# Stick-breaking sums as one-pass products with a high and a low part of the softplus, two heads' columns side by side, sums one unit lower

## The chip, the cores and the metric

One core of one Trainium2 chip runs the whole program. The metric is the device time of one execution in microseconds. Three runs of the kernel before took 2954.62 to 2955.89 us, median 2955.03 us.

## The reference, cut to what matters

Two networks run one after the other on 256 tokens of width 2048. The second one has two layers, and each layer has four mixers of eight heads (head width 64). The change touches one of them, stick-breaking attention, and nothing that feeds it:

```python
def stick_breaking_attention(q, k, v):      # z = q.k / 8, s < t
    z = jnp.einsum('bhqd,bhkd->bhqk', qi, k) * SCALE
    log_1mb = jnp.where(causal, jax.nn.log_sigmoid(-z), 0.0)      # minus the softplus of z
    after = lax.cumsum(log_1mb, axis=3, reverse=True) - log_1mb
    log_a = jnp.where(causal, jax.nn.log_sigmoid(z) + after, NEG)
    return jnp.einsum('bhqk,bhkd->bhqd', jnp.exp(log_a), v)
```

With W the softplus of z, the weight of key s for query t is exp(z - (sum of W over the keys s to t-1)). The kernel makes these sums as a matrix product: keys lie in the partitions, and a triangle of ones (`low`) is multiplied with W. A second block of 128 keys adds its whole sum to the first block by a square of ones (`tri[:, P:2P]`).

## The kernel before, in words

Nearly all the work is projections. A projection is cut into units: one unit is 256 rows of a weight matrix by 512 columns (512 KB). For each unit SyncE loads the weights (`w_raw`), ScalarE rounds them to a high part (L403, `w_hi`), VectorE subtracts to get the low part (L410, `w_lo`), and TensorE does 12 products of 512 columns: eight with the high part (L550 in this stage), four with the low part (L521). There are four weight slots, so ScalarE and VectorE prepare unit p+4 once unit p has been multiplied (ScalarE waits for `w_used`, VectorE for ScalarE).

Every engine runs its instructions in the order in which they are written. The order is written by hand: in the stage `rest{l}` of layer l (0 or 1), which has 96 units in 12 column blocks of 8, each engine's code has a dictionary from a position (the unit after which a step comes) to steps of the mixers. At position p TensorE has issued unit p, ScalarE has issued its part for unit p+4 and VectorE its part for unit p+4, each followed by the steps of position p. In the last unit of each column block (7, 15, ..., 55, 63) ScalarE also empties the two accumulators (L574, L577) before its part of the weights.

Stick-breaking attention takes positions 45 to 67. Its eight heads go through in four pieces q of two heads. Here is the way of one piece (positions for piece 0; piece 2 is 12 later):

- TensorE makes scores, L1553 and L1555 (45, `pe_stick_z`); VectorE scales and masks them into stZ, L1598, and forms -|z| in stW, L1600 (45);
- ScalarE takes Exp, L1630 (46), and Ln, L1635 (47); VectorE adds max(z, 0), L1606 (48, `softplus`), which makes W;
- TensorE makes the sums, L1566 to L1568 (50, `pe_stick_r`), with plain float32 operands; TensorE waits there for the softplus (`st_sp`);
- VectorE subtracts the sums from z, L1612 (50, `weights`); ScalarE takes Exp, L1640 (51); TensorE multiplies with the values, L1577 and L1578 (55, `pe_stick_v`).

Piece 1 has its sums at 52, piece 2 at 62, piece 3 at 64. The same positions carry steps of the head norms of another mixer: on ScalarE a square root after unit 60 (L2032, `act_heads`), on VectorE `dve_heads(l, 2, step)`: step 4 at 61 (L2037 to L2041, five small instructions), step 5 at 62 (L2047), step 6 at 63 (L2053).

A float32 product appears in the trace as two records per instruction of the program, a product of float32r operands as one.

Of the kernel before, what the change touches and what calls it, by code (L numbers as in the profile page):

```python
# [45 lines left out]
def program(nc, a):  # L46
    ctx = ExitStack()
    with ctx:
        def sem(name):
            return ctx.enter_context(nc.semaphore(name))  # L50
# [7 lines left out]
        def at(name, shape, off, dt=F32):  # L58
            return nc.alloc_sbuf_tensor_at(name, [P] + list(shape), dt, offset=off)
# [61 lines left out]
        junk1 = at("junk1", [TB, D], SCR)  # L121
        stZ = at("stZ", [4, 384], SCR)
        stW = at("stW", [4, 384], SCR + 6144)

        ident = new("ident", [P])
        causal = new("causal", [TB, SEQ])
        dilated = new("dilated", [TB, SEQ])
        tri = new("tri", [2 * P])
        low = new("low", [P])
        strictT = new("strictT", [384])  # L130
        cs2 = new("cs2", [2, TB, 32])
        inv = new("inv", [96])
        gcols = new("gcols", [len(GAINS), KT])
        hgain = new("hgain", [2, 2, 3, 64])
        fbias = new("fbias", [2, TB, 8])
# [111 lines left out]
        st_exp = sem("st_exp")  # L247
        st_ln = sem("st_ln")
        st_sp = sem("st_sp")
        st_r = sem("st_r")  # L250
        st_d = sem("st_d")
        st_a = sem("st_a")
# [1145 lines left out]
        def flat(ap):  # L1398
            return ap.rearrange("p a n -> p (a n)")
# [139 lines left out]

        def piece(q):  # L1540
            p = 2 * (q % 2)
            return q // 2, p, stZ[:, p:p + 2], stW[:, p:p + 2], (q // 2) * 256 + p * 64

        def pe_stick_z(pe, l, q):
            g, p, _, _, _ = piece(q)
# [12 lines left out]

        def pe_stick_r(pe, l, q):
            g, p, Z, W, _ = piece(q)  # L1560
            pe.wait_ge(st_sp, 4 * l + q + 1)
            if q >= 1:
                pe.wait_ge(st_d, 4 * l + q)
            for hh in range(2):

                nc.tensor.matmul(ps[:, 2 + hh, 0:256], low[:], W[:, hh, 0:256], start=True, stop=False)  # L1566
                nc.tensor.matmul(ps[:, 2 + hh, 128:256], tri[:, P:2 * P], W[:, hh, 256:384], start=False, stop=True)
                mm = nc.tensor.matmul(ps[:, 2 + hh, 256:384], low[:], W[:, hh, 256:384], start=True, stop=True)  # L1568
            mm.then_inc(st_r, 1)

        def pe_stick_v(pe, l, q):
            g, p, Z, W, c0 = piece(q)
            pe.wait_ge(st_a, 4 * l + q + 1)
            for hh in range(2):
                v = [proj(2, 1)[:, kb, c0 + hh * 64:c0 + (hh + 1) * 64] for kb in range(2)]
                o = ps[64 * hh:64 * hh + 64, 4 + p]
                nc.tensor.matmul(o[:, 0:SEQ], v[0], Z[:, hh, 0:SEQ], start=True, stop=False)  # L1577
                mm = nc.tensor.matmul(o[:, P:SEQ], v[1], Z[:, hh, SEQ:384], start=False, stop=True)  # L1578
            mm.then_inc(st_o, 1)


        def pe_stick(pe, l, pos_):
            steps = {45: [(pe_stick_z, 0), (pe_stick_z, 1)], 50: [(pe_stick_r, 0)], 52: [(pe_stick_r, 1)],
                     55: [(pe_stick_v, 0), (pe_stick_v, 1)], 57: [(pe_stick_z, 2), (pe_stick_z, 3)],
                     62: [(pe_stick_r, 2)], 64: [(pe_stick_r, 3)], 67: [(pe_stick_v, 2), (pe_stick_v, 3)]}
            if pos_ == 45:
                pe.wait_ge(o_done, stages[f"m{l}"][7]["group"] + 1)
            if pos_ == 55:
                pe.wait_ge(row_free[1], in_rest(l, 9))
            for step, q in steps.get(pos_, []):  # L1590
                step(pe, l, q)

        def dve_stick(dve, l, pos_):
            def scores(q):
                g, p, Z, W, _ = piece(q)
                dve.wait_ge(st_z, 4 * l + q + 1)
                m = strictT[:].rearrange("p (o n) -> p o n", o=1).broadcast_to([P, 2, 384])
                vlink(nc.vector.scalar_tensor_tensor(out=Z, in0=ps[:, 4 + p:6 + p, 0:384], scalar=0.125, in1=m,  # L1598
                                                     op0=ALU.mult, op1=ALU.add))
                nc.vector.scalar_tensor_tensor(out=W, in0=Z, scalar=-1.0, in1=Z, op0=ALU.mult,  # L1600
                                               op1=ALU.min).then_inc(st_neg, 1)

            def softplus(q):
                g, p, Z, W, _ = piece(q)
                dve.wait_ge(st_ln, 4 * l + q + 1)
                nc.vector.scalar_tensor_tensor(out=W, in0=Z, scalar=0.0, in1=W, op0=ALU.max,  # L1606
                                               op1=ALU.add).then_inc(st_sp, 1)

            def weights(q):
                g, p, Z, W, _ = piece(q)  # L1610
                dve.wait_ge(st_r, 4 * l + q + 1)
                nc.vector.tensor_tensor(Z, Z, ps[:, 2:4, 0:384], ALU.subtract).then_inc(st_d, 1)  # L1612

            def out(q):
                g, p, Z, W, c0 = piece(q)
                dve.wait_ge(st_o, 4 * l + q + 1)
                nc.vector.tensor_copy(out_home(1)[:, q], ps[:, 4 + p, 0:SEQ]).then_inc(y_st, 1)

            steps = {45: [(scores, 0)], 46: [(scores, 1)], 48: [(softplus, 0)], 49: [(softplus, 1)], 50: [(weights, 0)],
                     52: [(weights, 1)], 55: [(out, 0), (out, 1)], 57: [(scores, 2)], 58: [(scores, 3)],  # L1620
                     60: [(softplus, 2)], 61: [(softplus, 3)], 62: [(weights, 2)], 64: [(weights, 3)],
                     67: [(out, 2), (out, 3)]}
            for step, q in steps.get(pos_, []):
                step(q)

        def act_stick(act, l, pos_):
# [5 lines left out]
            def logs(q):  # L1632
                g, p, Z, W, _ = piece(q)
                act.wait_ge(st_exp, 4 * l + q + 1)
                nc.scalar.activation(W, W, ACT.Ln, bias=1.0).then_inc(st_ln, 1)  # L1635

            def weights(q):
                g, p, Z, W, _ = piece(q)
                act.wait_ge(st_d, 4 * l + q + 1)
                nc.scalar.activation(Z, Z, ACT.Exp).then_inc(st_a, 1)  # L1640

            steps = {46: [(power, 0)], 47: [(power, 1), (logs, 0)], 48: [(logs, 1)], 51: [(weights, 0)], 53: [(weights, 1)],
                     58: [(power, 2)], 59: [(power, 3), (logs, 2)], 60: [(logs, 3)], 63: [(weights, 2)],
                     65: [(weights, 3)]}
            for step, q in steps.get(pos_, []):
                step(q)

# [774 lines left out]
        def _(dve):  # L2422
# [39 lines left out]
            def xo_ffn(l):  # L2462
                dve_add_out(dve, f"xo{l}", f"ffn{l}")
                owed["dve"] += dve_norm_steps(dve, f"ffn{l}")
                dve_ffn(dve, l)

            xo_ffn(0)

            def xattn1():
# [26 lines left out]
            for l in range(2):  # L2496
# [11 lines left out]

                def in_rest_dve(pos_):
                    steps = {1: (1, 2), 2: (1, 3), 4: (1, 4), 5: (1, 5), 6: (1, 6), 7: (1, 7), 8: (1, 8),  # L2510
                             51: (2, 0), 54: (2, 1), 57: (2, 2), 58: (2, 3), 61: (2, 4), 62: (2, 5), 63: (2, 6),
                             65: (2, 7), 67: (2, 8)}
                    dve_mixers(dve, l, pos_)
                    dve_stick(dve, l, pos_)
                    if pos_ in steps:
                        dve_heads(dve, l, *steps[pos_])
# [81 lines left out]
```

## Time and profile before

| | us |
|---|---|
| median of 3 runs | 2955.03 |
| the profiled execution | 2954.37 |
| its span, first to last instruction | 2952.6 |
| TensorE busy in the span | 2943.2 |
| VectorE busy | 2019.8 |
| ScalarE busy | 1459.5 |

A row of a timeline reads: start in us from the span's start, duration in us, engine, line of the kernel, instruction, what it writes and reads, the tile's partitions by elements, and how many instructions were merged; in brackets the engine's idle time before it and what ended it. PE is TensorE, PEld its weight loads (they overlap its products), DVE VectorE, ACT ScalarE. Products are pipelined: the distance between two starts is the cost of one, its duration is longer.

### The profile page before, as it was taken

To read this page: it belongs to the slowest core of one execution; us is meant where nothing else is said; L and a number is where in the kernel's file an instruction comes from. 1 tells how busy PE (TensorE), PEld (TensorE's weight loads), DVE (VectorE), ACT (ScalarE), POOL (GpSimd) and SP (SyncE) were. 2 spreads that over 40 slices of the span, in tenths; PEclk is the share of its full clock that TensorE was granted. 3 is DMA by queue.
4 is the path that set the end of the run, shared out by engine and by line. 5 is a ranking of instruction groups with operands and counts; after the bars stand their busy time and mean duration, and the time that the engine had idled before them with its cause. 6 is when DMAs were issued, how large, how long until landed. Compare 5 with 4: busy or idle time off the path is not lost.

```text
span 2952.6 us, 38103 instructions
## 1 busy us (share of the span) xinstructions
PE 2943.2 (100%) x13686; PEld 2421.3 (82%) x13686; DVE 2019.8 (68%) x2680; ACT 1459.5 (49%) x1822; POOL 289.9 (10%) x265
## 2 busy tenths in 40 slices
PE   9999999999999999999999999999999999999999
PEld 7888888888888778888888888888878888888887
DVE  6666766766557868667667665667787677777764
ACT  6554444444445554554444444455555545465553
POOL 0110000000005331100000000003400000420000
PEclk9999999999999999999999999999999999999999
DMA  7766666666666546666666666666555556655555
GB/s 266 232 183 194 189 196 192 192 192 197 194 194 188 159 137 194 199 190 192 194 195 192 192 192 194 187 198 200 158 170 157 164 181 185 190 154 168 158 164 171
DMA packets 281234, 549.44 MB, mean 186 GB/s; under 512 B 16928, under 2 KB 19760, under 8 KB 280720
## 3 DMA queue, kind: packets, MB, share of 16 engines
q1 hardware_dynamic: 276928, 531.45, 59.4%
q0 software_dynamic: 4176, 16.26, 1.6%
q8 instruction: 82, 1.34, 0.2%
q14 instruction: 48, 0.39, 0.0%
HBM read 540.82 MB, written 6.82 MB: 185 GB/s over the span
## 4 chain that ended last, share of the span: by engine, by line
PE 98%; DVE 1%; DMA 0%; ACT 0%; issue 0%; SPq 0%; DVEq 0%; ACTq 0%
PE ps L494 24%; PE ps L1018 22%; PE ps L550 15%; PE ps L502 12%; PE ps L1025 11%; PE ps L521 8%; PE ps L1171 1%; PE ps L1238 1%; PE ps L1271 1%; PE ps L1146 0%; PE ps L828 0%; PE ps L769 0%; PE ps L1299 0%; DMA w_raw<-xattn_w_kv 0%; DVE ps L873 0%; PE ps L1566 0%
## 5 line engine op out<-in xcount | busy, mean ns | idle before, releaser
L410 DVE TENSOR_TENSOR w_lo<-w_raw,w_hi 128x1024 fp32r<-128x1024 f32 x1008 | 1251.6, 1246 | 847.5 <-ACT w_hi L403 837.9
L403 ACT ACTIVATE w_hi<-w_raw 128x1024 fp32r<-128x1024 f32 x1008 | 1065.8, 1059 | 1355.3 <-PE ps L502 549.4
L1018 PE MATMUL ps<-w_hi,actT_hi 128*128 128x512 f32 x1408 | 548.1, 389 | 0.0
L1018 PE MATMUL ps<-w_hi,actT_lo 128*128 128x512 f32 x1408 | 547.8, 389 | 0.0
L550 PE MATMUL ps<-w_hi,actT_hi 128*128 128x512 f32 x960 | 387.0, 403 | 0.0
L1025 PE MATMUL ps<-w_lo,actT_hi 128*128 128x512 f32 x1408 | 376.3, 389 | 0.0
L550 PE MATMUL ps<-w_hi,actT_lo 128*128 128x512 f32 x960 | 374.8, 390 | 0.0
L494 PE MATMUL ps<-w_hi,hidT_hi 128*128 128x512 f32 x864 | 318.9, 390 | 0.8 <-DVE hidT_hi L1327 0.8
L1025 PEld LDWEIGHTS ps<-w_lo,actT_hi 128*128 128x128 f32 x1408 | 264.3, 188 | 54.9
L1018 PEld LDWEIGHTS ps<-w_hi,actT_hi 128*128 128x128 f32 x1408 | 264.3, 188 | 54.8
L1018 PEld LDWEIGHTS ps<-w_hi,actT_lo 128*128 128x128 f32 x1408 | 264.3, 188 | 54.8
L494 PE MATMUL ps<-w_hi,hidT_lo 128*128 128x512 f32 x736 | 286.3, 389 | 0.0
L521 PE MATMUL ps<-w_lo,actT_hi 128*128 128x512 f32 x960 | 261.9, 389 | 0.0
L550 PEld LDWEIGHTS ps<-w_hi,actT_hi 128*128 128x128 f32 x960 | 180.3, 188 | 46.0 <-issue 5.3
L502 PE MATMUL ps<-w_lo,hidT_hi 128*128 128x512 f32 x800 | 213.9, 389 | 0.0
L521 PEld LDWEIGHTS ps<-w_lo,actT_hi 128*128 128x128 f32 x960 | 180.2, 188 | 38.2
L550 PEld LDWEIGHTS ps<-w_hi,actT_lo 128*128 128x128 f32 x960 | 180.5, 188 | 35.0 <-issue 0.7
L494 PEld LDWEIGHTS ps<-w_hi,hidT_hi 128*128 128x128 f32 x864 | 161.8, 188 | 34.3 <-issue 1.1
L502 PEld LDWEIGHTS ps<-w_lo,hidT_hi 128*128 128x128 f32 x800 | 150.2, 188 | 31.2
L962 POOL COPY x<-sg 128x1024 f32 (+1 forms) x14 | 27.2, 1945 | 1403.2 <-DVE sg L942 1368.1
L1076 DVE STREAM_TRANSPOSE ps<-hid 32x256 f32<-32x256 f32 x352 | 160.5, 456 | 6.4
L494 PEld LDWEIGHTS ps<-w_hi,hidT_lo 128*128 128x128 f32 x736 | 138.2, 188 | 28.6
(311 smaller groups left out, 3165.2 us busy)
## 6 DMA issues: line engine op xcount, KB each, us to landing
w_raw<-ffn_w_in SPq DMA_DIRECT2D x352, 512.0 KB, 4.3
w_raw<-w_in SPq DMA_DIRECT2D x256, 512.0 KB, 3.7
w_raw<-ffn_w_out SPq DMA_DIRECT2D x176, 512.0 KB, 4.6
w_raw<-w_out SPq DMA_DIRECT2D x64, 512.0 KB, 4.1
w_raw<-attn_w_in SPq DMA_DIRECT2D x48, 512.0 KB, 3.9
w_raw<-xattn_w_kv SPq DMA_DIRECT2D x32, 512.0 KB, 7.0
w_raw<-attn_w_out SPq DMA_DIRECT2D x32, 512.0 KB, 3.8
w_raw<-xattn_w_q SPq DMA_DIRECT2D x16, 512.0 KB, 3.8
```

The costliest lines, as they stand in the source:

```text
L403: nc.scalar.activation(w_hi[:, v % NS], w_raw[:, v % NS], ACT.Copy).then_inc(w_hi_done, 1)
L410: nc.vector.tensor_tensor(w_lo[:, v % NS], w_raw[:, v % NS], w_hi[:, v % NS].bitcast(F32), ALU.subtract).then_inc(w_lo_done, 1)
L494: nc.tensor.matmul(ps[:, 2 * half + tb, 0:li.width], lhs(ks[kk], tb), w_hi[:, s, c:c + li.width], start=(j == 0 and kk == 0 and part == 0) ...
L502: mm = nc.tensor.matmul(ps[:, 2 * half + tb, 0:li.width], hi(ks[kk], tb), w_lo[:, s, c:c + li.width], start=False, stop=(j == li.units - 1 ...
L521: mm = nc.tensor.matmul(ps[:, 2 * half + tb], hi(k, tb), w_lo[:, s, kk * CB:(kk + 1) * CB], start=False, stop=(k == KT - 1))
L550: nc.tensor.matmul(ps[:, 2 * half + tb], lhs(k, tb), w_hi[:, s, kk * CB:(kk + 1) * CB], start=(k == 0 and part == 0), stop=False)
L1018: nc.tensor.matmul(ps[:, 2 * b + tb], lhs[:, k, tb * P:(tb + 1) * P], w_hi[:, s, kk * CB:(kk + 1) * CB], start=(k == 0 and part == 0), sto ...
L1025: mm = nc.tensor.matmul(ps[:, 2 * b + tb], actT_hi[:, k, tb * P:(tb + 1) * P], w_lo[:, s, kk * CB:(kk + 1) * CB], start=False, stop=(k == ...
L1076: ins = nc.vector.transpose(ps[32 * f:32 * f + 32, 4:6].rearrange("p b (k h t) -> p h (b k) t", k=2, h=TB) [:, :, :, 32 * a:32 * a + 32], ...
L1171: mm = nc.tensor.matmul(o, un["q"][h], un["k"][h], start=un["row"] is None, stop=un["row"] is None or h >= 2)
L1238: mm = nc.tensor.transpose(ps[:, psum + t // 4, (t % 4) * P:(t % 4 + 1) * P], S(n)[:, SLOT[h], kb * P:(kb + 1) * P], ident[:])
L1271: mm = nc.tensor.matmul(out, un["v"](h, kb), pt[:, kb:2, kb * 4 + h, :], start=(kb == 0), stop=(kb == 1))
```

## The change

The softplus W is split into a high part, rounded to float32r by ScalarE (`high_part`), and the rest, by VectorE (`low_part`, written over W). The sums are then products of float32r operands, once with the high and once with the low part, with float32r copies of the triangle and the square of ones that VectorE makes once. The columns of two heads lie side by side, so that one product has 512 columns, one adds the second key block's sums (256 columns, into two runs of 128), one has 256. TensorE waits for the low part (`st_lo`) instead of the softplus. The mask and scale of the scores become two instructions, of 512 and 256 columns. The sums and all after them come one position lower down in the order: sums at 51, 53, 63, 65; Exp of ScalarE at 52, 54, 64, 66; the high parts at 49, 50, 61, 62, the low parts at 50, 51, 62, 63; the subtraction of the sums at 51, 53, 63, 65. Steps 6 and 7 of `dve_heads` go from 63 and 65 to 64 and 66. Two constants (`low`, `inv`) move in memory, into regions that are used later for other things.

```diff
--- before.py
+++ after.py
@@ -121,15 +121,19 @@
         junk1 = at("junk1", [TB, D], SCR)
         stZ = at("stZ", [4, 384], SCR)
         stW = at("stW", [4, 384], SCR + 6144)
+        stW_lo = at("stW_lo", [4, 384], SCR + 6144, F32R)
+        stW_hi = [at("stW_hi0", [768], SCR + 12288, F32R), at("stW_hi1", [768], SG + 4096, F32R)]
 
         ident = new("ident", [P])
         causal = new("causal", [TB, SEQ])
         dilated = new("dilated", [TB, SEQ])
         tri = new("tri", [2 * P])
-        low = new("low", [P])
+        low = at("low", [P], U + 57344)
+        low_r = new("low_r", [P], F32R)
+        ones_r = new("ones_r", [P], F32R)
         strictT = new("strictT", [384])
         cs2 = new("cs2", [2, TB, 32])
-        inv = new("inv", [96])
+        inv = at("inv", [96], U + 26624)
         gcols = new("gcols", [len(GAINS), KT])
         hgain = new("hgain", [2, 2, 3, 64])
         fbias = new("fbias", [2, TB, 8])
@@ -247,6 +251,9 @@
         st_exp = sem("st_exp")
         st_ln = sem("st_ln")
         st_sp = sem("st_sp")
+        st_hi = sem("st_hi")
+        st_lo = sem("st_lo")
+        sums_r = sem("sums_r")
         st_r = sem("st_r")
         st_d = sem("st_d")
         st_a = sem("st_a")
@@ -1539,7 +1546,11 @@
 
         def piece(q):
             p = 2 * (q % 2)
-            return q // 2, p, stZ[:, p:p + 2], stW[:, p:p + 2], (q // 2) * 256 + p * 64
+            return q // 2, p, flat(stZ[:, p:p + 2]), flat(stW[:, p:p + 2]), (q // 2) * 256 + p * 64
+
+        def heads_of(t, lo, n):
+
+            return t[:, lo:lo + 2 * n].rearrange("p (h n) -> p h n", h=2)
 
         def pe_stick_z(pe, l, q):
             g, p, _, _, _ = piece(q)
@@ -1558,14 +1569,17 @@
 
         def pe_stick_r(pe, l, q):
             g, p, Z, W, _ = piece(q)
-            pe.wait_ge(st_sp, 4 * l + q + 1)
+            pe.wait_ge(st_lo, 4 * l + q + 1)
+            if q == 0:
+                pe.wait_ge(sums_r, 1)
             if q >= 1:
                 pe.wait_ge(st_d, 4 * l + q)
-            for hh in range(2):
-
-                nc.tensor.matmul(ps[:, 2 + hh, 0:256], low[:], W[:, hh, 0:256], start=True, stop=False)
-                nc.tensor.matmul(ps[:, 2 + hh, 128:256], tri[:, P:2 * P], W[:, hh, 256:384], start=False, stop=True)
-                mm = nc.tensor.matmul(ps[:, 2 + hh, 256:384], low[:], W[:, hh, 256:384], start=True, stop=True)
+            for part, w in enumerate((stW_hi[q % 2], flat(stW_lo[:, p:p + 2]))):
+
+                nc.tensor.matmul(ps[:, 2], low_r[:], w[:, 0:512], start=(part == 0), stop=False)
+                nc.tensor.matmul(heads_of(ps[:, 2], 0, 256)[:, :, P:SEQ], ones_r[:], heads_of(w, 512, 128), start=False,
+                                 stop=(part == 1))
+                mm = nc.tensor.matmul(ps[:, 3, 0:256], low_r[:], w[:, 512:768], start=(part == 0), stop=(part == 1))
             mm.then_inc(st_r, 1)
 
         def pe_stick_v(pe, l, q):
@@ -1574,15 +1588,15 @@
             for hh in range(2):
                 v = [proj(2, 1)[:, kb, c0 + hh * 64:c0 + (hh + 1) * 64] for kb in range(2)]
                 o = ps[64 * hh:64 * hh + 64, 4 + p]
-                nc.tensor.matmul(o[:, 0:SEQ], v[0], Z[:, hh, 0:SEQ], start=True, stop=False)
-                mm = nc.tensor.matmul(o[:, P:SEQ], v[1], Z[:, hh, SEQ:384], start=False, stop=True)
+                nc.tensor.matmul(o[:, 0:SEQ], v[0], Z[:, hh * SEQ:(hh + 1) * SEQ], start=True, stop=False)
+                mm = nc.tensor.matmul(o[:, P:SEQ], v[1], Z[:, 512 + hh * P:512 + (hh + 1) * P], start=False, stop=True)
             mm.then_inc(st_o, 1)
 
 
         def pe_stick(pe, l, pos_):
-            steps = {45: [(pe_stick_z, 0), (pe_stick_z, 1)], 50: [(pe_stick_r, 0)], 52: [(pe_stick_r, 1)],
+            steps = {45: [(pe_stick_z, 0), (pe_stick_z, 1)], 51: [(pe_stick_r, 0)], 53: [(pe_stick_r, 1)],
                      55: [(pe_stick_v, 0), (pe_stick_v, 1)], 57: [(pe_stick_z, 2), (pe_stick_z, 3)],
-                     62: [(pe_stick_r, 2)], 64: [(pe_stick_r, 3)], 67: [(pe_stick_v, 2), (pe_stick_v, 3)]}
+                     63: [(pe_stick_r, 2)], 65: [(pe_stick_r, 3)], 67: [(pe_stick_v, 2), (pe_stick_v, 3)]}
             if pos_ == 45:
                 pe.wait_ge(o_done, stages[f"m{l}"][7]["group"] + 1)
             if pos_ == 55:
@@ -1594,9 +1608,10 @@
             def scores(q):
                 g, p, Z, W, _ = piece(q)
                 dve.wait_ge(st_z, 4 * l + q + 1)
-                m = strictT[:].rearrange("p (o n) -> p o n", o=1).broadcast_to([P, 2, 384])
-                vlink(nc.vector.scalar_tensor_tensor(out=Z, in0=ps[:, 4 + p:6 + p, 0:384], scalar=0.125, in1=m,
-                                                     op0=ALU.mult, op1=ALU.add))
+                for lo, n, mark in ((0, SEQ, vmark), (SEQ, P, vlink)):
+                    m = strictT[:, lo:lo + n].rearrange("p (o n) -> p o n", o=1).broadcast_to([P, 2, n])
+                    mark(nc.vector.scalar_tensor_tensor(out=heads_of(Z, 2 * lo, n), in0=ps[:, 4 + p:6 + p, lo:lo + n],
+                                                        scalar=0.125, in1=m, op0=ALU.mult, op1=ALU.add))
                 nc.vector.scalar_tensor_tensor(out=W, in0=Z, scalar=-1.0, in1=Z, op0=ALU.mult,
                                                op1=ALU.min).then_inc(st_neg, 1)
 
@@ -1606,19 +1621,25 @@
                 nc.vector.scalar_tensor_tensor(out=W, in0=Z, scalar=0.0, in1=W, op0=ALU.max,
                                                op1=ALU.add).then_inc(st_sp, 1)
 
+            def low_part(q):
+                g, p, Z, W, _ = piece(q)
+                dve.wait_ge(st_hi, 4 * l + q + 1)
+                nc.vector.tensor_tensor(flat(stW_lo[:, p:p + 2]), W, stW_hi[q % 2][:].bitcast(F32),
+                                        ALU.subtract).then_inc(st_lo, 1)
+
             def weights(q):
                 g, p, Z, W, _ = piece(q)
                 dve.wait_ge(st_r, 4 * l + q + 1)
-                nc.vector.tensor_tensor(Z, Z, ps[:, 2:4, 0:384], ALU.subtract).then_inc(st_d, 1)
+                nc.vector.tensor_tensor(Z, Z, flat(ps[:, 2:4])[:, 0:768], ALU.subtract).then_inc(st_d, 1)
 
             def out(q):
                 g, p, Z, W, c0 = piece(q)
                 dve.wait_ge(st_o, 4 * l + q + 1)
                 nc.vector.tensor_copy(out_home(1)[:, q], ps[:, 4 + p, 0:SEQ]).then_inc(y_st, 1)
 
-            steps = {45: [(scores, 0)], 46: [(scores, 1)], 48: [(softplus, 0)], 49: [(softplus, 1)], 50: [(weights, 0)],
-                     52: [(weights, 1)], 55: [(out, 0), (out, 1)], 57: [(scores, 2)], 58: [(scores, 3)],
-                     60: [(softplus, 2)], 61: [(softplus, 3)], 62: [(weights, 2)], 64: [(weights, 3)],
+            steps = {45: [(scores, 0)], 46: [(scores, 1)], 48: [(softplus, 0)], 49: [(softplus, 1)], 50: [(low_part, 0)],
+                     51: [(low_part, 1), (weights, 0)], 53: [(weights, 1)], 55: [(out, 0), (out, 1)], 57: [(scores, 2)], 58: [(scores, 3)],
+                     60: [(softplus, 2)], 61: [(softplus, 3)], 62: [(low_part, 2)], 63: [(low_part, 3), (weights, 2)], 65: [(weights, 3)],
                      67: [(out, 2), (out, 3)]}
             for step, q in steps.get(pos_, []):
                 step(q)
@@ -1634,14 +1655,20 @@
                 act.wait_ge(st_exp, 4 * l + q + 1)
                 nc.scalar.activation(W, W, ACT.Ln, bias=1.0).then_inc(st_ln, 1)
 
+            def high_part(q):
+                g, p, Z, W, _ = piece(q)
+                act.wait_ge(st_sp, 4 * l + q + 1)
+                nc.scalar.activation(stW_hi[q % 2][:], W, ACT.Copy).then_inc(st_hi, 1)
+
             def weights(q):
                 g, p, Z, W, _ = piece(q)
                 act.wait_ge(st_d, 4 * l + q + 1)
                 nc.scalar.activation(Z, Z, ACT.Exp).then_inc(st_a, 1)
 
-            steps = {46: [(power, 0)], 47: [(power, 1), (logs, 0)], 48: [(logs, 1)], 51: [(weights, 0)], 53: [(weights, 1)],
-                     58: [(power, 2)], 59: [(power, 3), (logs, 2)], 60: [(logs, 3)], 63: [(weights, 2)],
-                     65: [(weights, 3)]}
+            steps = {46: [(power, 0)], 47: [(power, 1), (logs, 0)], 48: [(logs, 1)], 49: [(high_part, 0)],
+                     50: [(high_part, 1)], 52: [(weights, 0)], 54: [(weights, 1)],
+                     58: [(power, 2)], 59: [(power, 3), (logs, 2)], 60: [(logs, 3)], 61: [(high_part, 2)],
+                     62: [(high_part, 3)], 64: [(weights, 2)], 66: [(weights, 3)]}
             for step, q in steps.get(pos_, []):
                 step(q)
 
@@ -2464,6 +2491,9 @@
                 owed["dve"] += dve_norm_steps(dve, f"ffn{l}")
                 dve_ffn(dve, l)
 
+            dve.wait_ge(consts_in, 16 * len(CONSTS))
+            nc.vector.tensor_copy(low_r[:], low[:])
+            nc.vector.tensor_copy(ones_r[:], tri[:, P:2 * P]).then_inc(sums_r, 1)
             xo_ffn(0)
 
             def xattn1():
@@ -2508,8 +2538,8 @@
 
                 def in_rest_dve(pos_):
                     steps = {1: (1, 2), 2: (1, 3), 4: (1, 4), 5: (1, 5), 6: (1, 6), 7: (1, 7), 8: (1, 8),
-                             51: (2, 0), 54: (2, 1), 57: (2, 2), 58: (2, 3), 61: (2, 4), 62: (2, 5), 63: (2, 6),
-                             65: (2, 7), 67: (2, 8)}
+                             51: (2, 0), 54: (2, 1), 57: (2, 2), 58: (2, 3), 61: (2, 4), 62: (2, 5), 64: (2, 6),
+                             66: (2, 7), 67: (2, 8)}
                     dve_mixers(dve, l, pos_)
                     dve_stick(dve, l, pos_)
                     if pos_ in steps:
```

## Rows read from the trace of the kernel before

**Rows 1.** The page's busy time of each engine in the span (share, instructions).

```profile
PE 2943.2 (100%) x13686; PEld 2421.3 (82%) x13686; DVE 2019.8 (68%) x2680; ACT 1459.5 (49%) x1822; POOL 289.9 (10%) x265
```

**Rows 2.** The page's chain that ended last, shares by engine.

```profile
PE 98%; DVE 1%; DMA 0%; ACT 0%; issue 0%; SPq 0%; DVEq 0%; ACTq 0%
```

**Rows 3.** Waits of TensorE: for whom, us in total, times, longest.

```profile
PE ps L828 <- DVE hidT_lo L802: 1.4, 1, 1.4
```

**Rows 4.** Timeline of TensorE, layer 0: unit 62, sums, unit 63.

```profile
2256.85 0.39 PE L550 MATMUL ps<-w_hi,actT_hi 128*128 128x512 f32 x1
...
2259.57 0.59 PE L1566 MATMUL ps<-stW,low 128*128 128x256 f32 x2
...
2261.56 0.40 PE L550 MATMUL ps<-w_hi,actT_lo 128*128 128x512 f32 x1
```

**Rows 5.** Timeline of TensorE: first and last of 32 float32r products of 256 columns.

```profile
1993.21 0.28 PE L2102 MATMUL ps<-actT_hi,wf_both 128*16 128x256 f32 x1
...
1996.78 0.28 PE L2103 MATMUL ps<-actT_lo,wf_both 128*8 128x256 f32 x1
```

**Rows 6.** One line's instructions, ns min/median/max, first and last start, forms.

```profile
L1635 ACT ACTIVATE stW<-stW x8: 827/839/848, 2215.3 to 2748.4; 128x768 f32<-128x768 f32 x8
L1598 DVE SCALAR_TENSOR_TENSOR stZ<-ps,strictT x8: 948/951/951, 2206.6 to 2742.6; 128x768 f32<-128x768 f32 x8
L1617 DVE COPY pall<-ps x8: 414/416/419, 2240.0 to 2771.2; 128x256 f32<-128x256 f32 x8
```

**Rows 7.** Timeline of VectorE: 512 columns with a mask.

```profile
2787.93 0.69 DVE L1185 SCALAR_TENSOR_TENSOR S<-ps,causal 128x512 f32<-128x512 f32 x1
```

**Rows 8.** Timeline of VectorE before the block `xo0`.

```profile
149.08 1.23 DVE L410 TENSOR_TENSOR w_lo<-w_raw,w_hi 128x1024 fp32r<-128x1024 f32 x1 [3.08 <-ACT w_hi L403]
```

**Rows 9.** Timeline of TensorE, layer 0: sums of piece 0.

```profile
2219.76 0.59 PE L1566 MATMUL ps<-stW,low 128*128 128x256 f32 x2
```

**Rows 10.** Timeline of VectorE, layer 0: softplus and subtraction of piece 0.

```profile
2218.31 0.95 DVE L1606 SCALAR_TENSOR_TENSOR stW<-stZ,stW 128x768 f32<-128x768 f32 x1
...
2222.32 0.95 DVE L1612 TENSOR_TENSOR stZ<-stZ,ps 128x768 f32<-128x768 f32 x1
```

**Rows 11.** Timeline of ScalarE, layer 0: its part of the weights at position 50.

```profile
2220.01 1.06 ACT L403 ACTIVATE w_hi<-w_raw 128x1024 fp32r<-128x1024 f32 x1 [1.19 <-PE ps L521]
```

**Rows 12.** Timeline of VectorE, layer 0: pieces 2 and 3, positions 60 to 62.

```profile
2258.30 0.95 DVE L1606 SCALAR_TENSOR_TENSOR stW<-stZ,stW 128x768 f32<-128x768 f32 x1
...
2261.52 0.95 DVE L1606 SCALAR_TENSOR_TENSOR stW<-stZ,stW 128x768 f32<-128x768 f32 x1
2262.39 0.35 DVE L2037 RECIPROCAL rr<-rt 128x32 f32<-128x32 f32 x1
...
2264.81 0.95 DVE L1612 TENSOR_TENSOR stZ<-stZ,ps 128x768 f32<-128x768 f32 x1
```

**Rows 13.** Timeline of ScalarE, layer 0: positions 60 to 62.

```profile
2257.87 1.28 ACT L2032 ACT_TABLE_LOAD   x1
...
2259.30 1.99 ACT L403 ACTIVATE w_hi<-w_raw 128x1024 fp32r<-128x1024 f32 x2
```

**Rows 14.** Timeline of TensorE, layer 0: unit 64, sums of piece 3.

```profile
2264.10 0.39 PE L550 MATMUL ps<-w_hi,actT_hi 128*128 128x512 f32 x1
...
2266.99 0.59 PE L1566 MATMUL ps<-stW,low 128*128 128x256 f32 x2
```

**Rows 15.** Timeline of VectorE, layer 1: subtraction of piece 2.

```profile
2756.22 0.95 DVE L1612 TENSOR_TENSOR stZ<-stZ,ps 128x768 f32<-128x768 f32 x1
```

**Rows 16.** Timeline of TensorE, layer 1: sums of piece 2.

```profile
2750.99 0.59 PE L1566 MATMUL ps<-stW,low 128*128 128x256 f32 x2
```

**Rows 17.** Timeline of ScalarE, layer 0: Exp of piece 3.

```profile
2272.74 0.83 ACT L1640 ACTIVATE stZ<-stZ 128x768 f32<-128x768 f32 x1
```

**Rows 18.** Timeline of TensorE, layer 0: values of pieces 2 and 3.

```profile
2277.04 0.66 PE L1577 MATMUL ps<-stZ,pall 128*64 128x256 f32 x4
```

**Rows 19.** Timeline of TensorE at the start: float32 products of 512 columns.

```profile
1.46 3.78 PE L2246 MATMUL ps<-warm 128*128 128x512 f32 x4 [1.46 <-DVE warm L2423]
```

## The prediction

> **What bounds the kernel now.** I read the page first. TensorE is busy over the whole span, and every other engine has room [rows 1]; the chain of work that ended last lies on it for 98% [rows 2]. So every instruction taken from TensorE is time won, and work added to VectorE and ScalarE costs nothing, except where TensorE is made to wait for it. Then the list of TensorE's waits: the longest ones are 1.4 to 1.5 us and all lie in the first 80 us [rows 3]. Nothing in the stick-breaking stage is waited for, and a wait there would be new. Last the timelines of that stage, because the change lengthens the road from the softplus to the sums, and each engine works in a fixed order.
>
> **The gain: the products.** One unit is 12 products of 512 columns and runs from 2256.85 to 2259.57, 2.72 us or 0.227 us for each [rows 4]. The sums of a piece start at 2259.57, and the second product of the next unit at 2261.56, so they take 2261.56 - 0.227 - 2259.57 = 1.76 us, the short stop at the change from float32 to float32r included. In their place stand six float32r products: two of 512 columns, four of 256. For 512 columns I take 0.227. For 256 columns the nearest rows are 32 float32r products that run from 1993.21 to 1996.78, 0.115 us apart [rows 5]; they have small stationary tiles, so the bounds are 0.115 and the 0.227 of a full one. New sum: 2 x 0.227 + 4 x 0.115 = 0.91 us (1.36 at the upper bound). That saves 0.85 us for each of eight pieces, 6.8 us in all (3.2 at the upper bound).
>
> **What VectorE and ScalarE get.** For each piece:
> - The high part is a ScalarE copy of 768 columns. Exp and Ln over the same tile take 0.84 us [rows 6], and I take that; it is no table function of its own, as the weight copies between the others load no table.
> - The low part is a VectorE subtraction of 768 columns, 0.95 us as its neighbours over the same tile [rows 10].
> - The scores in two instructions: 0.69 for 512 columns [rows 7] and 0.42 for 256 [rows 6] against 0.95 for one [rows 6]. Without a wait between them the second starts some 0.09 us before the end of the first, as neighbours do (2261.52 + 0.95 against a start at 2262.39) [rows 12]. So + 0.07 us (between 0 and 0.16).
> - Once, early, two copies of 128 columns on VectorE, under 0.3 us each. They stand after the last step of the block before `xo0`, where VectorE is idle for 3.08 us in front of its next weight part [rows 8]. Zero; without that cover 0.6 us.
> The two moved constants change no instruction, zero.
>
> By the busy time all this is hidden: 1.8 us for ScalarE and VectorE together in each piece, in a stage where they have a third to a half of their time free. What counts is the order.
>
> **Piece 0, the wait at position 51.** TensorE now reaches the sums after unit 51, and without the sums in front of that unit it gets there at 2219.76 + 2.72 = 2222.48 [rows 9]. What it needs is the low part of piece 0. On VectorE that stands at position 50 behind its weight part, exactly where the subtraction (L1612) stood, which started at 2222.32 [rows 10]. That time is bound by VectorE's own queue, softplus 0, weight part, softplus 1, weight part, one after the other, and by ScalarE's weight part at position 50, which began at 2220.01 [rows 11], as soon as unit 50 was done. The high part fits in front of that: softplus 0 ends at 2219.26 [rows 10], the copy at about 2220.2, which makes the weight part 0.15 late; VectorE gets to it only at 2221.2 anyway. So the low part ends at 2222.32 + 0.95 + 0.07 (the later scores) = 2223.34. TensorE waits 0.86 us, and starting again costs it 0.15 to 0.2: in unit 64 a wait for an emptied accumulator at 2265.0 makes the unit 2.89 long instead of 2.72 [rows 14]. I take 1.05 us (0.5 to 1.4).
>
> **Piece 2, the wait at position 63.** The same place 12 positions on, but here the queues carry the head norms. TensorE arrives at 2259.57 + 2.72 = 2262.29 [rows 4]. The low part of piece 2 stands on VectorE at position 62 where L1612 stood, and that one started at 2264.81 [rows 12]. It can't be earlier, since the work in front of it is not moved by the change: ScalarE's square root with its table load from 2257.87 holds the weight part of position 61 (the first of the merged two) until 2259.30 [rows 13]; behind it on VectorE come the weight part, softplus 3, the five small instructions of the norm from 2262.39 [rows 12], and the weight part of position 62. The high part is ready in time (ScalarE is through with that weight part near 2260.3, + 0.84). So the low part ends at 2264.81 + 0.95 + 0.07 = 2265.83, TensorE waits 3.54 us, and with the start 3.74 us (3.2 to 4.1). Before the change nothing of this was seen, because the sums of piece 2 needed only the softplus that started at 2258.30 [rows 12].
>
> What is behind the waiting product on TensorE is the whole of unit 64 and everything after it. What is given back: ScalarE empties the accumulators during the wait, so the 0.17 us stop in unit 64 goes [rows 14].
>
> **Pieces 1 and 3.** Their low parts stand at 51 and 63, the sums at 53 and 65, two units on. For piece 1 the low part is done near 2226, TensorE comes near 2229.9; for piece 3 near 2269 against 2272.4. No wait. The subtraction and the Exp come one position later too. Before, the Exp of piece 3 ended at 2273.6 and TensorE needed it at 2277.04 [rows 17, 18], 3.5 us of room; one position less leaves about 0.7 us. Zero, with 0.7 us of margin.
>
> **The sum.** Each layer: four pieces save 4 x 0.85 = 3.4; the waits take 1.05 + 3.74 = 4.79; 0.17 comes back. That is + 1.2 us. Layer 1 repeats it: its subtraction of piece 2 starts 5.23 us after the sums of piece 2 began [rows 15, 16], in layer 0 it is 5.24 [rows 4, 12]. Two layers: + 2.4 us. The profiled execution took 2954.37 us (span 2952.6, 1.8 outside it), so 2956.8 for one like it; the median of the runs is 0.66 above that execution, and from 2955.03 it gives **2957.4 us**. About 0.2%, 5.9 us, is what a measurement here can tell from no change.
>
> **The rivals.**
> - *The wait does not bind, the full gain shows.* 2955.0 - 6.8 = 2948.2. For it speaks that the products are the bound and that VectorE is 68% busy [rows 1]. Against it: the low part of piece 2 would have to be ready 3.5 us sooner than the instruction that stood in its place [rows 4, 12]. With only the wait of piece 0 gone it would still be 2955.3. Chance 0.06.
> - *The waits let TensorE's clock fall.* The longest wait of the kernel before is 1.4 to 1.5 us [rows 3] and the products after it kept their distance; one of 3.5 us occurs nowhere, so the trace neither shows nor excludes it. At the start, where TensorE came from idle, four records of float32 products of 512 columns, two passes each, took 3.78 us [rows 19], 0.47 for a pass: the pace of the lower level (1.2 GHz), though the granted clock of the page's slices reads 9 tenths or more there too. The 0.227 of the units is the pace of the upper (2.4 GHz). One unit at half pace is 2.7 us more; after the long wait of each layer + 5.4, so 2962.8. It decides if the clock falls at all behind a wait of this length. Chance 0.05. The Trainium skill, TensorE: Matmul & The Clock Gate (HAM oscillation), says that an array left idle long enough goes back to half its clock and needs sustained work to return; by that rule the wait of piece 2 would be such a place, and it would give the time of this rival. No row of before shows it.
> - *The split products are not one-pass where a result goes into two runs of 128 columns.* The second block's product would cost four passes, about 0.45 us instead of 0.115: 16 x 0.34 = + 5.4, so 2962.8. Only the float32r rows with whole runs speak against it [rows 5]. The change would then not do what it says. Chance 0.03.
>
> **How the numbers follow.** 0.86 for the forecast, whose own range comes from the bounds: the waits 0.5 to 1.4 and 3.2 to 4.1, twice, and 256-column products a little dearer than 0.115, 2955.5 to 2959.5. The run's own scatter adds a microsecond. To leave no more than 2 in 10 out I widen it to 2953.5 to 2960.5, which takes in a wait of piece 2 that is a microsecond shorter. Faster by over 0.2% needs under 2949.1: 0.06. Slower by over 0.2% needs over 2960.9: the two slower rivals, 0.08. Within: 0.86.
>
> **What would show it.** In the trace after, TensorE should wait for VectorE's low part in front of the sums of pieces 0 and 2 of each layer, about 1 us and 3.7 us, and in front of no others; the six products of a piece should take 0.9 us; the low part of piece 2 should start about 5.2 us after the end of unit 62. It is wrong if the wait of piece 2 is under 2 us, if sums take over 1.2 us, or if units after the long wait take longer than 2.72 us.

## The result and the profile after

The changed kernel takes 2961.43 us, median of 14 runs (2958.91 to 2963.87); the kernel before, in as many runs beside it, 2954.99. The ratio is 1.002, 95% interval 1.0014 to 1.0027: 6.4 us slower. The forecast was 2957.4, range 2953.5 to 2960.5.

The page of the changed kernel answers [rows 1] and [rows 2]:

```profile
PE 2941.2 (99%) x13638; PEld 2417.8 (82%) x13638; DVE 2027.3 (68%) x2698; ACT 1465.5 (50%) x1830; POOL 291.3 (10%) x265
...
PE 96%; DVE 2%; ACT 1%; DMA 1%; issue 0%; SPq 0%; ACTq 0%; DVEq 0%
```

TensorE has less to do and the span is longer, 2960.6 us. Its waits, against [rows 3], say where it stood (us in total, times, longest):

```profile
PE ps L1579 <- DVE stW_lo L1627: 8.3, 4, 3.4
```

Four waits for the low part, two in each layer, as forecast. The shorter of the two, of layer 0, and the sums of piece 1, which nothing holds up:

```profile
2224.98 0.50 PE L1579 MATMUL ps<-stW_hi,low_r 128*128 128x512 f32 x1 [0.73 <-DVE stW_lo L1627]
...
2231.51 0.39 PE L1579 MATMUL ps<-stW_hi,low_r 128*128 128x512 f32 x1
...
2232.44 0.40 PE L557 MATMUL ps<-w_hi,actT_hi 128*128 128x512 f32 x1
```

The timeline of TensorE around the sums of piece 2 in layer 0, where [rows 4] and [rows 14] stood:

```profile
2262.78 0.61 PE L528 MATMUL ps<-w_lo,actT_hi 128*128 128x512 f32 x2
2266.81 0.50 PE L1579 MATMUL ps<-stW_hi,low_r 128*128 128x512 f32 x1 [3.42 <-DVE stW_lo L1627]
2267.15 0.28 PE L1580 MATMUL ps<-stW_hi,ones_r 128*128 128x256 f32 x1
...
2267.85 0.40 PE L557 MATMUL ps<-w_hi,actT_hi 128*128 128x512 f32 x1
2268.09 0.56 PE L557 MATMUL ps<-w_hi,actT_lo 128*128 128x512 f32 x1
2268.45 0.63 PE L557 MATMUL ps<-w_hi,actT_hi 128*128 128x512 f32 x1
2268.88 0.63 PE L557 MATMUL ps<-w_hi,actT_lo 128*128 128x512 f32 x1
...
2271.01 1.34 PE L528 MATMUL ps<-w_lo,actT_hi 128*128 128x512 f32 x4
2272.19 0.39 PE L557 MATMUL ps<-w_hi,actT_hi 128*128 128x512 f32 x1
```

Unit 64 begins at 2267.85 and its products are soon 0.43 us apart, not 0.227: half the pace. It ends at 2272.19, after 4.34 us instead of 2.72. The granted clock of 2 us stretches shows the same thing (stretch, its length, TensorE's busy time and instructions, granted clock, DMA); layer 0, then layer 1:

```profile
2264.00:2266.00 2.00, 0.00 (x0) 1.00 0.72 252
2266.00:2268.00 2.00, 1.19 (x7) 1.00 0.39 77
2268.00:2270.00 2.00, 2.00 (x7) 0.54 0.48 185
2270.00:2272.00 2.00, 2.00 (x7) 0.61 0.82 236
2272.00:2274.00 2.00, 2.00 (x10) 1.00 0.07 27
```

```profile
2758.00:2760.00 2.00, 0.00 (x0) 0.92 0.72 249
2760.00:2762.00 2.00, 1.03 (x4) 0.50 0.37 62
2762.00:2764.00 2.00, 2.00 (x7) 0.50 0.52 200
2764.00:2766.00 2.00, 2.00 (x6) 0.50 0.70 209
2766.00:2768.00 2.00, 2.00 (x10) 0.88 0.14 53
```

A granted clock of 1.00 is the level of 2.4 GHz, 0.50 that of 1.2; a value between them is a stretch with both. In both layers TensorE's clock went from 2.4 to 1.2 GHz at a wait of 3.42 us, but not at its end. In layer 1 it fell during the wait, so the sums were slow too: 0.92 for the stretch from 2758 puts the fall near 2759.7, 2.1 us after the last product before it had ended (2757.54). In layer 0 the sums ran at the full pace and the fall came near 2268.2, about 1.3 us after they had started. In the kernel before no 2 us stretch inside its span has a granted clock under 1.00. The slow rows cost 4.34 - 2.72 = 1.62 us in layer 0; in layer 1 sums and unit ran from 2760.97 to 2767.30, 6.33 against 1.04 + 2.72 (the sums of layer 0, 2266.81 to 2267.85, and a unit), 2.57 us.

The low part itself lies where the prediction put it. VectorE, layer 0, against [rows 12]:

```profile
2262.53 0.95 DVE L1621 SCALAR_TENSOR_TENSOR stW<-stZ,stW 128x768 f32<-128x768 f32 x1
2263.40 0.34 DVE L2064 RECIPROCAL rr<-rt 128x32 f32<-128x32 f32 x1
...
2264.67 1.22 DVE L417 TENSOR_TENSOR w_lo<-w_raw,w_hi 128x1024 fp32r<-128x1024 f32 x1
2265.81 0.95 DVE L1627 TENSOR_TENSOR stW_lo<-stW,stW_hi 128x768 fp32r<-128x768 f32 x1
```

For the accounts of a layer I take the time between two copies of GpSimd outside it, the last before layer 0 and the first behind its mixers. How much later such a copy starts than in the kernel before is called its lag. Kernel before, then changed kernel:

```profile
1967.60 2.09 POOL L962 COPY x<-hid 128x1024 f32 x1 [57.75 <-DVE hid L942]
...
2393.74 2.09 POOL L962 COPY x<-sg 128x1024 f32 x1 [49.06 <-DVE sg L942]
```

```profile
1969.23 2.10 POOL L969 COPY x<-hid 128x1024 f32 x1 [57.75 <-DVE hid L949]
...
2398.10 2.09 POOL L969 COPY x<-sg 128x1024 f32 x1 [49.06 <-DVE sg L949]
```

426.14 and 428.87 us: layer 0 costs 2.73 more. Layer 1, taken as all that follows the second copy, costs 8.0 (the spans) - 4.36 (the lag at 2393.74) = 3.64, and 1.63 of the 8.0 were there before the change's stage began, at 1967.60.

### The profile page after: what moved, and what is told of

Read it like the earlier page. It is cut to its first block, busy times and chain, and to the rows that moved or that the text cites. A ratio compares the mean times of both kernels' runs of the same rounds, so it can differ in the third digit from the quotient of the medians.

```text
span 2960.6 us, 38035 instructions
## 1 busy us (share of the span) xinstructions
PE 2941.2 (99%) x13638; PEld 2417.8 (82%) x13638; DVE 2027.3 (68%) x2698; ACT 1465.5 (50%) x1830; POOL 291.3 (10%) x265
## 4 chain that ended last, share of the span: by engine, by line
PE 96%; DVE 2%; ACT 1%; DMA 1%; issue 0%; SPq 0%; ACTq 0%; DVEq 0%
PE ps L501 24%; PE ps L1025 22%; PE ps L557 14%; PE ps L509 12%; PE ps L1032 11%; PE ps L528 7%; PE ps L1178 1%; PE ps L1245 1%; DVE w_lo L417 1%; PE ps L1278 1%; PE ps L1153 0%; ACT w_hi L410 0%; PE ps L835 0%; PE ps L1306 0%; DMA mem_s<-mem 0%
```

## The experiments

All are compared with runs of the kernel before on the same chip, median 2955.32 for the first four and 2955.39 for the last four. "Layer 0" is the difference in the time between the two copies in the profiled execution. An interval of 0.0009 either way is 2.7 us, so a difference of a microsecond between two medians is read from the traces and not from them.

| kernel | median us | ratio, 95% interval | layer 0, us | waits in the stage, each layer, us |
|---|---|---|---|---|
| changed | 2961.43 | 1.002, 1.0014 to 1.0027 | + 2.73 | 0.7, 3.4 |
| e8, changed again | 2962.59 | 1.0019, 1.001 to 1.0028 | + 3.78 | 0.75, 3.4 |
| e1, wait filled | 2958.96 | 1.001, 1.0001 to 1.0019 | + 1.21 | 0.8, 0.25 |
| e3, norm later | 2956.01 | 1.0003, 0.9993 to 1.0012 | - 0.14 | 0.7, 2.1 |
| e4, order only | 2955.60 | 1.0, 0.9991 to 1.0009 | - 0.17 | none |
| e7, setup only | 2955.96 | 1.0, 0.9991 to 1.0009 | - 0.01 | none |
| e2, low parts first | 2953.04 | 0.9991, 0.9982 to 1.0 | - 1.71 | 1.2, for an accumulator |
| e5, and high part 3 later | 2952.14 | 0.9985, 0.9976 to 0.9994 | - 2.07 | 0.8, sums of piece 3 |
| e6, and the square root later | 2949.42 | 0.9978, 0.9968 to 0.9988 | - 3.29 | none |

**e1_filled.** In `pe_stick_r`, the wait for `st_lo` moved behind this:

```diff
+            if q == 2:
+                for k in range(14):
+                    nc.tensor.matmul(ps[:, 2], low_r[:], flat(actT_hi[:, k:k + 2]), start=(k == 0), stop=(k == 13))
+            pe.wait_ge(st_lo, 4 * l + q + 1)
```

> The changed kernel with TensorE kept busy while it waits for the low part of piece 2: in front of that wait, in each layer, it makes 14 float32r products of 512 columns (3.2 us) whose result is overwritten. Theory 1 (the half clock behind the 3.4 us idle time is what took the time past the forecast): no stretch at the lower clock in this trace, the wait in front of the sums of piece 2 shrinks to about 0.3 us, the sums still start at the same place behind VectorE, and the time is that of the changed kernel without the slow stretches, 2957 to 2958 us, with less scatter from run to run. Rival (the wait and what follows it cost more than was worked out, clock or no clock): 2961 us as the changed kernel.

Measured 2958.96 us. TensorE in layer 0:

```profile
2265.34 3.33 PE L1578 MATMUL ps<-actT_hi,low_r 128*128 128x512 f32 x14
2268.93 0.50 PE L1582 MATMUL ps<-stW_hi,low_r 128*128 128x512 f32 x1 [0.25 <-DVE stW_lo L1630]
...
2269.97 0.40 PE L557 MATMUL ps<-w_hi,actT_hi 128*128 128x512 f32 x1
...
2272.70 0.39 PE L557 MATMUL ps<-w_hi,actT_hi 128*128 128x512 f32 x1
```

The sums start as late as before, but unit 64 takes 2.73 us and no stretch of the stage is slow. Layer 0 costs + 1.21 us, where the prediction has + 1.2, layer 1 6.0 - 4.87 = 1.13. So the wait costs what was worked out, and the rest of the changed kernel's loss in the two layers, 6.37 - 2.34 = 4.03 us, is the clock. The median is a microsecond above the expectation; that lies outside the two layers (the profiled execution was 3.66 us late at 1967.60), see below.

**e3_root_late.** VectorE's five small instructions of the norm behind the low part of piece 2:

```diff
-                             51: (2, 0), 54: (2, 1), 57: (2, 2), 58: (2, 3), 61: (2, 4), 62: (2, 5), 64: (2, 6),
+                             51: (2, 0), 54: (2, 1), 57: (2, 2), 58: (2, 3), 62: (2, 5), 64: (2, 6),
...
+                    if pos_ == 62:
+                        dve_heads(dve, l, 2, 4)
```

> The changed kernel with only the five small instructions of the head norm moved on VectorE from position 61 to 62, behind the low part of piece 2. Theory 1: the wait in front of the sums of piece 2 falls by their 1.25 us, to about 2.2 us, that of piece 0 stays at 0.7; the clock stays at the upper level behind it, so the time falls by more than the instructions moved: by 2.5 us for the waits and by the slow stretches, to 2955 us (2954 to 2956). Rival (the clock falls behind a wait of this length too): 2959 us, with slow stretches in the trace.

Measured 2956.01 us, at the edge of the expected range. The wait is shorter by 1.28 us, and the clock stays (granted clock of 2 us stretches, TensorE):

```profile
2264.00:2266.00 2.00, 0.18 (x1) 1.00 0.87 261
2266.00:2268.00 2.00, 2.00 (x11) 1.00 0.87 240
2268.00:2270.00 2.00, 2.00 (x10) 1.00 0.05 19
```

1.25 us of work moved out of the way takes 2.87 us out of layer 0 (+ 2.73 to - 0.14): the surplus is the slow unit. In layer 1 the wait is 2.14 us too, and no stretch is slow.

**e4_lower_only.** The kernel before with the order alone:

```diff
-            steps = {45: [(pe_stick_z, 0), (pe_stick_z, 1)], 50: [(pe_stick_r, 0)], 52: [(pe_stick_r, 1)],
+            steps = {45: [(pe_stick_z, 0), (pe_stick_z, 1)], 51: [(pe_stick_r, 0)], 53: [(pe_stick_r, 1)],
...
```

and likewise 63 and 65, the subtractions, Exp and norm steps as in the change.

> The kernel before with only the order of the change: float32 sums at 51, 53, 63, 65 and all after them one position lower, no high and low parts, one score instruction. Theory: the positions cost nothing by themselves, since the softplus is ready long before and the Exp of piece 3 still has some 0.7 us of room: 2955 us, within 0.5 us of the kernel before. Rival (the later sums make the Exp or the values late, or move the next mixer): 2956.5 us or more, with a wait of TensorE in front of the values.

Measured 2955.60: nothing. Layer 0 even gains the 0.17 us stop in unit 64.

**e7_setup_only.** The kernel before with the constants moved and the two early copies:

```diff
-        low = new("low", [P])
+        low = at("low", [P], U + 57344)
+        low_r = new("low_r", [P], F32R)
+        ones_r = new("ones_r", [P], F32R)
...
+            dve.wait_ge(consts_in, 16 * len(CONSTS))
+            nc.vector.tensor_copy(low_r[:], low[:])
+            nc.vector.tensor_copy(ones_r[:], tri[:, P:2 * P]).then_inc(sums_r, 1)
```

> The kernel before with only the setup of the change: the two constants at their new places and the two early copies on VectorE with their wait for the constants; its float32 sums read the triangle from the copy. Theory: nothing of the setup costs time, 2955.3 us as the kernel before, within 0.5; the 1.6 us by which the changed kernel's profiled execution is late before the stick-breaking stage is scatter of executions. Rival (the setup moves the start of the kernel or the attention block of the first network): 2956.5 us or more, with a like lag at 72 us and at 1230 us.

Measured 2955.96, 0.6 us above the kernel before with an interval that holds zero. The copies (0.22 us each) do not stand in the idle 3.08 us that the prediction named but behind the weight part that follows it, and VectorE is still idle behind them:

```profile
152.66 0.22 DVE L2473 CAST low_r<-low 128x128 fp32r<-128x128 f32 x1
152.80 0.22 DVE L2474 CAST ones_r<-tri 128x128 fp32r<-128x128 f32 x1
153.74 1.23 DVE L413 TENSOR_TENSOR w_lo<-w_raw,w_hi 128x1024 fp32r<-128x1024 f32 x1 [0.72 <-ACT w_hi L406]
```

Its profiled execution was 2.44 us late at 72 us all the same, before the copies and after a slow stretch from about 9 to 13 us, and 3.06 late at 1230. Executions differ there, e4 without the setup too (0.54 us late at 72 us); whether the setup adds half a microsecond is left open.

**e2_low_first.** Only VectorE's order:

```diff
-            ... 49: [(softplus, 1)], 50: [(low_part, 0)],
+            ... 49: [(low_part, 0), (softplus, 1)],
...
-            ... 61: [(softplus, 3)], 62: [(low_part, 2)], ...
+            ... 61: [(low_part, 2), (softplus, 3)], ...
```

> The changed kernel with the low parts of pieces 0 and 2 one position earlier on VectorE, at 49 and 61, in front of softplus 1 and 3. Theory 1 (the waits are made by VectorE's order): no wait in front of the sums of piece 0, about 0.3 to 0.5 us in front of those of piece 2 (low part from 2261.6 to 2262.5 on the time axis of the kernel before, against TensorE at 2262.3), no slow clock; the four pieces' saving of 6.8 us shows nearly whole: 2949 us, between 2948 and 2950.5. Rival (ScalarE's high part is what comes last, or the products are dearer than worked out): a wait of over 1 us stays in front of piece 2, and the time stays at 2952 or above.

Measured 2953.04: neither. Of the waits for a low part only some 0.3 us in front of piece 2 are left, as theory 1 said (the sums start at 2262.49, TensorE could have at 2262.19), but the time missed its range by 2.5 us. The expectation forgot who waits for softplus 3. ScalarE, then TensorE, layer 0:

```profile
2263.34 0.84 ACT L1661 ACTIVATE stW_hi<-stW 128x768 fp32r<-128x768 f32 x1 [1.34 <-DVE stW L1621]
2264.09 0.67 ACT L581 ACTIVATE pall<-ps,rx 128x512 f32<-128x512 f32 x1
```

```profile
2264.91 0.47 PE L557 MATMUL ps<-w_hi,actT_hi 128*128 128x512 f32 x1 [1.20 <-ACT pall L581]
```

The high part of piece 3 stands waiting at position 62, and ScalarE's emptying of the accumulators of position 63 is queued behind it; unit 64 needs them.

**e5_high3_late.** e2, and on ScalarE:

```diff
-                     62: [(high_part, 3)], 64: ...
+                     63: [(high_part, 3)], 64: ...
```

> The run with the low parts first (49 and 61), and in addition ScalarE's high part of piece 3 one position later, at 63 instead of 62, behind the emptying of the accumulators. In the run with the low parts first TensorE waited 1.20 us in each layer for an accumulator that ScalarE emptied only after that high part, which itself stood waiting 1.34 us for softplus 3. Theory: that wait goes, and with it some 1.3 us per layer: 2950.4 us (2949.5 to 2951.2), no wait over 0.3 us in the stick-breaking stage. Rival (piece 3 now comes late instead, its low part standing behind one more weight part): a new wait in front of the sums of piece 3 and a time of 2952 or more.

Measured 2952.14: here the rival was right. The new wait is in front of the sums of piece 3, for the subtraction of piece 2, which frees the accumulators and now stands behind low part 3 (VectorE 2268.97 and 2269.84, TensorE starts at 2270.93):

```profile
2270.93 0.47 PE L1579 MATMUL ps<-stW_hi,low_r 128*128 128x512 f32 x1 [0.80 <-DVE stZ L1633]
```

**e6_both_late.** e5, and ScalarE's square root one position later:

```diff
-                    if pos_ == 60:
+                    if pos_ == 61:
                         act_heads(act, l, 2)
```

> As the run before, and ScalarE's square root of the head norm at 61 behind the high part of piece 2, instead of 60. Theory: the table load leaves the way of the weight part and the high part of position 61, so what wait is left in front of the sums of piece 2 (0.2 us) goes too: 2948.5 to 2950.5, the whole of the forecast's 6.8 us of product time. Rival (with the waits gone there is nothing left for it to help, and its table load now makes the weight part of 62 late): the same time as the run before within 0.5 us.

Measured 2949.42 us, in the expected range, 6.0 us below the kernel before and faster than e2 and e5. With the table load out of the way VectorE begins its next weight part 0.87 us after softplus 2 began, in e5 2.08 us after it, so it is 1.2 us ahead, and nothing waits. The sums of piece 2 follow at once:

```profile
2261.12 0.62 PE L528 MATMUL ps<-w_lo,actT_hi 128*128 128x512 f32 x2
2261.57 0.39 PE L1579 MATMUL ps<-stW_hi,low_r 128*128 128x512 f32 x1
2261.80 0.28 PE L1580 MATMUL ps<-stW_hi,ones_r 128*128 128x256 f32 x1
...
2262.38 0.28 PE L1582 MATMUL ps<-stW_lo,low_r 128*128 128x256 f32 x1
2262.68 0.47 PE L557 MATMUL ps<-w_hi,actT_hi 128*128 128x512 f32 x1
```

Layer 0 gains 3.29 us, of the 3.4 that the products save.

**e8_changed_again.** No edit.

> The changed kernel once more, unchanged, beside the three others on one chip. Theory 1 (the clock falls in the idle time in front of the sums of piece 2): again slow stretches right behind those two waits, though not of the same length as in the first profile, since the two layers of that one differed too (1.6 and 2.7 us); 2961 us. Rival (what was seen in the first profile was chance): no slow stretch there, and a time near 2957.5.

Measured 2962.59. Both layers have slow stretches at the same two waits, here with slow sums in both. Granted clock of the stretches in which it fell, then the sums of layer 0:

```profile
2264.00:2266.00 2.00, 0.00 (x0) 0.74 0.50 192
2758.00:2760.00 2.00, 0.00 (x0) 0.97 0.82 237
```


```profile
2266.18 0.80 PE L1579 MATMUL ps<-stW_hi,low_r 128*128 128x512 f32 x1 [3.42 <-DVE stW_lo L1627]
2266.78 0.41 PE L1580 MATMUL ps<-stW_hi,ones_r 128*128 128x256 f32 x1
...
2272.55 0.39 PE L557 MATMUL ps<-w_hi,actT_hi 128*128 128x512 f32 x1
```

The same working as above puts the falls near 2265.0 and 2759.9, 2.2 and 2.0 us after TensorE's last product had ended. The other runs fit that: the mean granted clock of a whole execution, listed to three places, is 0.999 or less in all 25 runs of the changed kernel, but 1.000 in 4 of the 11 of e1 and in 4 of the 11 of e3. Such a mean doesn't say where the clock was low.

## Why the prediction was wrong

- **The products: right.** In the changed kernel the sums of piece 1 take 2232.44 - 2231.51 = 0.93 us, against 0.91 forecast and 1.76 before. The product into two runs of 128 columns is 0.12 us from the next: one-pass, and that rival falls. e6 shows the saving in the time.
- **The wait of piece 0: right.** 0.73 us idle, a start 0.89 late (2224.98 against 2223.18 + 4 x 0.227) and a first product 0.10 slower make 0.99 of the forecast's 1.05.
- **The wait of piece 2: right.** 3.42 us idle; without it the sums would have started at 2263.23, so they are 3.58 late, and the slower start of the first product (0.34 instead of 0.227) makes it 3.7 of the forecast's 3.74. The chain that was named, weight part, softplus 3, norm, weight part, low part, is the one in the trace; e3 and e2 take single links out and move it by what they are long.
- **Pieces 1 and 3, the order, the setup: right**, no wait there, e4 and e7 near zero.
- **The sum: right for a TensorE that keeps its clock**, + 1.2 us a layer forecast, + 1.21 and + 1.13 in e1.
- **The step that failed: the price of what stands behind the long wait.** The forecast took unit 64 at 2.72 us, the pace of the upper clock, and gave the fall of the clock 0.05. It happened at all four long waits that were profiled, and cost 1.62 and 2.57 us in the first execution. The prediction's own sign of being wrong, units behind the long wait longer than 2.72 us, came true: 4.34. 2 x 1.2 + 1.62 + 2.57 = 6.6 us against 6.4 measured. That it fits to 0.2 us is in part luck, since that execution was 1.25 us above the median and the cost of the clock varies from one to the next. The rival was priced at 2962.8 and came out at 2961.4, since its slow stretch was taken as one whole unit at half pace, 2.7 us, and one of the two was shorter. The case for 0.05 was only that no wait of that length had been seen; with a new wait of 3.5 us, more than twice the longest of before, that was ignorance and not evidence, and it should have had a third or more. The Trainium skill, TensorE: Matmul & The Clock Gate (HAM oscillation), warns of just this, idle TensorE and a start at half the clock behind it; by that rule the trace agrees, at 3.42 us of waiting.
- e3 shows no fall at a wait of 2.14 us. That is no safe length: in three of the four long waits the clock had fallen 2.0 to 2.2 us after the last product had ended, and e3 was profiled once.
- In the profiled execution another 1.6 us came before the stage, from the start (1.15 us at 72 us) on. The profiled execution of the kernel before, 2954.37, lies 0.6 us below the median of its 14 runs, and 1.0 below those measured beside the variants. The profiles of the variants have 0.7 to 3.7 us of such lag at 1967.6, and the medians of e1 to e7 differ from that of the kernel before by 0.6 to 1.3 us more than their two layers account for. The low reference explains about 1 us of such a lag, but not this, as medians are compared with medians there. Each is well inside its interval of 2.7 us, yet all seven have one sign, and the kernel before was profiled only once; whether the variants start a little later wasn't settled.

## What to carry to other kernels

A step that frees a full engine pays only if the longer chain in front of it fits: write down for every in-order queue what stands ahead of each new link, because the cover of 30% idle time says nothing about the one place where the link must be done. A wait of several microseconds on TensorE must be priced with its clock: filling it with products that nobody needs gained 2.5 us in the medians (4.0 in the two layers of the profiles) though nothing came earlier, and shortening it by a third gained twice what it was shortened by. And when a link is pulled ahead, look for who waited for the one that it overtook: here e2 and e5 each turned one wait into another, and only the third move set the gain free.

## What was not expected of the hardware

- The length of the slow stretch varies from one execution to the next and between layers, though the wait does not: with 3.42 us of waiting each time, the clock fell 1.3 us after the products had started again (layer 0 of the first profile) or 2.0 to 2.2 us into the wait (the other three), which made 1.6 or, in layer 1 of the first profile, 2.6 us of loss. The runs of the changed kernel spread over 5.0 us for this reason or others, those of e6 over 2.5.
- The start of the kernel shows such falls too. TensorE waits there for the first rows of `mem`: 1.3 us in the profile of the kernel before, 2.0 to 3.0 us in all the others. In those of e1, e2, e5 and e7 (waits of 2.5, 2.4, 2.0 and 2.3 us) it then ran at half clock from about 9 to 12 or 13 us; in those of the changed kernel, e8, e6, e3 and e4 (2.3, 2.3, 2.4, 2.9 and 3.0 us) it kept the full clock. e7 and e8 waited 2.35 us alike, and only e7 lost the clock: the length of a wait alone does not decide.
